# Attention scores of two heads issued together, in the four 64x64 quadrants of TensorE's array

**Profiler page.** How to read it: one execution, slowest core, us unless ns; L and a number is a source line. 1 busy time by engine, 2 the same in 40 slices (tenths; PEclk the granted TensorE clock), 3 DMA queues, 4 the chain that set the end, 5 groups by cost and what they waited for, 6 DMA issues and landing times.

```text
span 602.0 us, 7668 instructions; the slowest of 8 cores (599.0 to 602.0 us)
## 1 busy us (share of the span) xinstructions
PE 581.2 (97%) x3308; PEld 423.9 (70%) x3308; DVE 275.1 (46%) x350; ACT 171.7 (29%) x233; POOL 105.6 (18%) x64
## 2 busy tenths in 40 slices
PE   7799999999999999999999999999999999999994
PEld 6578888888888888888888887447677357544441
DVE  3847555345353454444434524874961433032213
ACT  5544222132122322222214212852124322222111
POOL 3599995000000000000000000005910000000000
PEclk8889999999999999999999999999999999999998
DMA  7995223232242322422213224695299999999992
GB/s 215 312 324 157 70 94 117 71 127 83 75 135 70 108 102 71 139 71 88 88 36 125 85 73 136 191 317 164 72 293 297 293 347 340 345 342 343 325 341 65
DMA packets 18164, 106.08 MB, mean 176 GB/s; under 512 B 2769, under 2 KB 3921, under 8 KB 6098
## 3 DMA queue, kind: packets, MB, share of 16 engines
q1 hardware_dynamic: 18128, 105.59, 54.1%
q10 hardware_dynamic: 2, 0.00, 0.0%
HBM read 105.32 MB, written 0.26 MB: 175 GB/s over the span
## 4 chain that ended last, share of the span: by engine, by line
PE 87%; DMA 7%; DVE 3%; issue 1%; ACT 0%; SPq 0%; DVEq 0%; ACTq 0%
PE bank L1205 23%; PE bank L1206 22%; PE bank L1207 22%; PE bank L1219 10%; PE bank L1213 7%; DMA w_raw<-in_weights 5%; PE bank L1256 3%; DMA hT<-in_xT 2%; DVE n_lo L833 1%; DVE w_lo L1177 1%; PE bank L1272 0%; PE bank L1278 0%; DVE o_r L829 0%; DVE h_own L914 0%; DVE mixed_mem L966 0%
## 5 line engine op out<-in xcount | busy, mean ns | idle before, releaser
L1205 PE MATMUL bank<-n_hi,w_hi 128*128 128x512 f32 x384 | 152.8, 398 | 6.2 <-DVE w_lo L1177 6.2
L1206 PE MATMUL bank<-n_lo,w_hi 128*128 128x512 f32 x384 | 151.5, 395 | 0.0
L1207 PE MATMUL bank<-n_hi,w_lo 128*128 128x512 f32 x384 | 151.1, 393 | 0.0
L817 DVE TENSOR_TENSOR w_lo<-w_raw,w_hi 128x2048 fp32r<-128x2048 f32 (+1 forms) x37 | 84.3, 2280 | 35.0 <-ACT w_hi L477 35.0
L1205 PEld LDWEIGHTS bank<-n_hi,w_hi 128*128 128x128 f32 x384 | 73.2, 191 | 25.1 <-issue 6.6
L477 ACT ACTIVATE w_hi<-w_raw 128x2048 fp32r<-128x2048 f32 (+1 forms) x37 | 68.7, 1859 | 71.9 <-PE bank L1207 66.5
L1207 PEld LDWEIGHTS bank<-n_hi,w_lo 128*128 128x128 f32 x384 | 73.3, 191 | 15.7
L1206 PEld LDWEIGHTS bank<-n_lo,w_hi 128*128 128x128 f32 x384 | 73.1, 190 | 15.3 <-issue 0.2
L1205 PE MATMUL bank<-h_hi,w_hi 128*128 128x512 f32 x176 | 68.6, 390 | 1.7 <-issue 1.7
L1207 PE MATMUL bank<-h_hi,w_lo 128*128 128x512 f32 x176 | 68.5, 389 | 0.0
L1206 PE MATMUL bank<-h_lo,w_hi 128*128 128x512 f32 x176 | 68.5, 389 | 0.0
(11 more groups left out here) (200 smaller groups left out, 570.3 us busy)
## 6 DMA issues: line engine op xcount, KB each, us to landing
w_raw<-in_weights SPq DMA_DIRECT2D x94, 1024.0 KB, 13.5
hT<-in_xT SPq DMA_DIRECT2D x4, 512.0 KB, 8.7
w_raw<-in_weights SPq DMA_DIRECT2D x4, 256.0 KB, 9.9
memT_raw<-in_memT SPq DMA_DIRECT2D x1, 1024.0 KB, 27.1
w_raw<-in_weights SPq DMA_DIRECT2D x2, 512.0 KB, 4.2
mem_raw<-in_mem SPq DMA_DIRECT2D x1, 1024.0 KB, 11.7
const<-in_constants SPq DMA_DIRECT2D x1, 352.5 KB, 15.4
out_yT<-y SPq DMA_DIRECT2D x1, 256.0 KB, 2.6
```

What stands on the lines that cost most here:

```text
L817: dve.tensor_tensor(w_lo[s][:, 0:w], w_raw[s][:, 0:w], w_hi[HI_SLOT[n]][:, 0:w].bitcast(F32), ALU.subtract).then_inc(w_lo_dve, 1)
L1205: pe.matmul(dst, w[0], x[0], start=first, stop=False)
L1206: pe.matmul(dst, w[0], x[1], start=False, stop=False)
L1207: return pe.matmul(dst, w[1], x[0], start=False, stop=last)
```

**Timings so far.**

| what | before |
|---|---|
| time, median of 3 | 604.51 us (603.78 to 645.03) |
| the profiled execution | 603.77 us, span 602.0 us on the slowest core |
| spans of the 8 cores | 599.0 to 602.0 us, granted clock 0.987 to 0.989 |
| busy: PE, DVE, ACT, POOL | 581.2 us (97%), 275.1 us (46%), 171.7 us (29%), 105.6 us (18%) |
| mean of the DMA over the span | 176 GB/s |
| chain that ended last | PE 87%, DMA 7%, DVE 3% |

**Computes.**

```python
def differential_attention(q1, q2, k1, k2, v, lam):
    seq = q1.shape[1]
    scale = DA_HEAD_DIM ** -0.5            # head dim 64, 4 heads of two queries and two keys each
    outs = []
    for i in range(seq // Q_BLOCK):
        lo, hi = i * Q_BLOCK, (i + 1) * Q_BLOCK
        mask = jnp.arange(lo, hi)[:, None] >= jnp.arange(hi)[None, :]
        s1 = jnp.einsum("bqhd,bkhd->bhqk", q1[:, lo:hi], k1[:, :hi]).astype(jnp.float32) * scale
        s2 = jnp.einsum("bqhd,bkhd->bhqk", q2[:, lo:hi], k2[:, :hi]).astype(jnp.float32) * scale
        p1 = jax.nn.softmax(jnp.where(mask, s1, NEG_INF), axis=-1)
        p2 = jax.nn.softmax(jnp.where(mask, s2, NEG_INF), axis=-1)
        a = (p1 - lam * p2).astype(v.dtype)
        outs.append(jnp.einsum("bhqk,bkhd->bqhd", a, v[:, :hi]))
    return jnp.concatenate(outs, axis=1)
```

**Change tried.** The queries of the two softmaxes of a head are no longer laid out in a block-diagonal tile of 128 columns with zeros between; they stand one above the other in 64 columns. Each score product becomes a matmul over 64 partitions into 64 columns. Four of them (two heads, two softmaxes) go to the four different quadrants, first for the cosine part, then for the sine part. The odd head of a pair has its two softmaxes in exchanged halves of the partitions, so there is a second column of signs for it. The scores of heads 0 and 1 are issued after the first half of the second key tile, those of heads 2 and 3 after the first token block of the values; before, there was one head after each of these four steps: the second half of the first key tile, both halves of the second, and the first token block of the values. VectorE's order is changed to suit.

```diff
@@ -270,7 +270,8 @@
         top[0] += 4 * KB
 
         op_a = at("op_a", top[0], [P, DC, OWN])
-        qd_cos, qd_sin = more("qd_cos", [P, HEADS, 2 * OWN]), more("qd_sin", [P, HEADS, 2 * OWN])
+        qd_cos, qd_sin = more("qd_cos", [P, HEADS, OWN]), more("qd_sin", [P, HEADS, OWN])
+        top[0] += 2 * KB
         h_own = more("h_own", [P, DC, OWN])
         op_b = at("op_b", top[0], [P, DC, OWN])
         fold = at("fold", top[0], [P, HEADS, OWN])
@@ -302,7 +303,7 @@
         fold_1, ident = const[:, FOLD0:FOLD0 + OWN], const[:, IDENT0:IDENT0 + P]
         inv_freq, rope_sign = par[:, ROPE:ROPE + 1], par[:, ROPE + 1:ROPE + 2]
         lam_in = par[0:HD, LAM:LAM + 4]
-        eps, lam_exp, sign = small[:, 0:1], small[:, 1:3], small[:, 3:4]
+        eps, lam_exp, sign = small[:, 0:1], small[:, 1:3], small[:, 40:42]
         da_gain, r_col = small[:, 4:5], small[:, 8:12]
         keep_r, table_in = small[:, 5:6], small[:, 6:7]
         neg_max, row_sum, inverse, weight = small[:, 12:16], small[:, 16:20], small[:, 20:24], small[:, 24:28]
@@ -739,9 +740,7 @@
         def _(pool):
             pool.memset(ones[:, :], 1.0).then_inc(consts_set, 1)
             pool.memset(eps, EPS).then_inc(consts_set, 1)
-            pool.memset(qd_cos[:, :, :], 0.0).then_inc(consts_set, 1)
-            pool.memset(qd_sin[:, :, :], 0.0).then_inc(consts_set, 1)
-            pool.memset(sign[0:HD, :], 1.0).then_inc(sign_set, 1)
+            pool.memset(sign[:, :], 1.0).then_inc(sign_set, 1)
 
             steps = [0]
 
@@ -860,14 +859,9 @@
                 for m, (turn, ang) in enumerate(((0, ang_c), (1, ang_s), (0, ang_s), (1, ang_c))):
                     dve.tensor_tensor(q_part[:, m, :, :], by_head(bank[:, 0, turn * M:(turn + 1) * M]),
                                       each(ang[:, OWN0:T], HEADS), ALU.mult).then_inc(q_parts, 1)
-                dve.wait_ge(consts_set, 4)
                 dve.wait_ge(q_parts, 4)
-                for a in range(2):
-                    part, cols = slice(a * HD, (a + 1) * HD), slice(a * OWN, (a + 1) * OWN)
-                    dve.tensor_tensor(qd_cos[part, :, cols], q_part[part, 0, :, :], q_part[part, 1, :, :],
-                                      ALU.add).then_inc(q_set, 1)
-                    dve.tensor_tensor(qd_sin[part, :, cols], q_part[part, 2, :, :], q_part[part, 3, :, :],
-                                      ALU.subtract).then_inc(q_set, 1)
+                dve.tensor_tensor(qd_cos[:, :, :], q_part[:, 0, :, :], q_part[:, 1, :, :], ALU.add).then_inc(q_set, 1)
+                dve.tensor_tensor(qd_sin[:, :, :], q_part[:, 2, :, :], q_part[:, 3, :, :], ALU.subtract).then_inc(q_set, 1)
 
             def maximum(h):
                 dve.wait_ge(scores_done, h + 1)
@@ -878,7 +872,7 @@
 
                 dve.wait_ge(exp_done, h + 1)
                 step(dve.reciprocal(inverse[:, h:h + 1], row_sum[:, h:h + 1]))
-                step(dve.tensor_tensor(weight[:, h:h + 1], inverse[:, h:h + 1], sign, ALU.mult))
+                step(dve.tensor_tensor(weight[:, h:h + 1], inverse[:, h:h + 1], sign[:, h % 2:h % 2 + 1], ALU.mult))
                 dve.tensor_scalar(fold[:, h, :], fold_1, weight[:, h:h + 1], None, ALU.mult).then_inc(fold_set, 1)
 
             def aT_copy(h):
@@ -1008,8 +1002,12 @@
                                       ALU.subtract).then_inc(h_lo_done, 1)
                     if i == 0:
                         dve.wait_ge(lam_exped, 1)
-                        dve.scalar_tensor_tensor(out=sign[HD:P, :], in0=lam_exp[HD:P, 1:2], scalar=-LAMBDA_INIT,
-                                                 in1=lam_exp[HD:P, 0:1], op0=ALU.add, op1=ALU.subtract).then_inc(sign_set, 1)
+                        dve.wait_ge(sign_set, 1)
+                        for odd in range(2):
+                            part = slice((1 - odd) * HD, (2 - odd) * HD)
+                            dve.scalar_tensor_tensor(out=sign[part, odd:odd + 1], in0=lam_exp[part, 1:2],
+                                                     scalar=-LAMBDA_INIT, in1=lam_exp[part, 0:1], op0=ALU.add,
+                                                     op1=ALU.subtract).then_inc(sign_set, 1)
                         dve.tensor_scalar(da_gain, par[:, DA_G:DA_G + 1], 1.0 - LAMBDA_INIT, None,
                                           ALU.mult).then_inc(sign_set, 1)
                 elif kind == "down1":
@@ -1060,14 +1058,14 @@
                     dve.wait_ge(w_used, n + 1)
                     keys(1)
                 elif kind == "k":
-                    maximum(0)
                     sum_taps(0)
-                    dve.wait_ge(sign_set, 3)
-                    fold_weights(0)
                     dve.wait_ge(k_summed, 2)
                     keys(2)
+                    maximum(0)
+                    maximum(1)
                     sum_taps(1)
-                    maximum(1)
+                    dve.wait_ge(sign_set, 4)
+                    fold_weights(0)
                     fold_weights(1)
                     sum_taps(2)
                     dve.wait_ge(w_used, n + 1)
@@ -1076,8 +1074,8 @@
                     sum_taps(3)
                     maximum(2)
                     maximum(3)
+                    sum_taps(4)
                     fold_weights(2)
-                    sum_taps(4)
                     sum_taps(5)
                     aT_copy(1)
                     fold_weights(3)
@@ -1294,11 +1292,18 @@
                     last = in_halves(bank[:, 1, c * CW:(c + 1) * CW], u_rows[:, c * P:(c + 1) * P], ident[:, P - CW:P])
                 last.then_inc(u_turned, 1)
 
-            def scores(h):
-                pe.wait_ge(q_set, 4)
-                pe.wait_ge(keys_set, 2 * h + 2)
-                in_halves(bank[:, 4 + h, :], qd_cos[:, h, :], k_cos[:, h, :], True, False)
-                in_halves(bank[:, 4 + h, :], qd_sin[:, h, :], k_sin[:, h, :], False, True).then_inc(scores_done, 1)
+            def scores(p):
+
+                pe.wait_ge(q_set, 2)
+                pe.wait_ge(keys_set, 4 * p + 4)
+                for q, k in ((qd_cos, k_cos), (qd_sin, k_sin)):
+                    for odd in range(2):
+                        for a in range(2):
+                            h, part = 2 * p + odd, slice(a * HD, (a + 1) * HD)
+                            to = (a + odd) % 2 * OWN
+                            last = pe.matmul(bank[to:to + OWN, 4 + h, :], q[part, h, :], k[part, h, :],
+                                             start=q is qd_cos, stop=q is qd_sin)
+                last.then_inc(scores_done, 2)
 
             def fold_probs(h):
 
@@ -1443,9 +1448,8 @@
                             last = product(bank[:, 4 + 2 * i + j, :], w_cols(n, k * 2 * P + j * P),
                                            (n_hi[:, k, :], n_lo[:, k, :]), k == 0, k == DC - 1)
                         last.then_inc(w_used if j else k_summed, 1)
-                        scores_after = 2 * i + j - 1
-                        if scores_after >= 0:
-                            scores(scores_after)
+                        if i == 1 and j == 0:
+                            scores(0)
                 elif kind == "v":
                     for t in range(TT):
                         if i == 0 and t == 0:
@@ -1462,7 +1466,7 @@
                             last.then_inc(v_summed, 1)
                         if i == 0:
                             if t == 0:
-                                scores(3)
+                                scores(1)
                             fold_probs(t)
                         elif t == 0:
                             pe.wait_ge(conv_biased, 1)
```

**Outcome.** About level: a run takes 0.26% more time than it did.

The time is 606.47 us (median of 9), against 604.51 us before. The ratio is 1.0026, with a 95% interval of 1.0015 to 1.0037: the change made the kernel slower by about 1.6 us. In some executions some cores had a lower mean granted clock (0.94 in place of 0.99) and took some per cent longer; every ratio here compares only executions without such a difference between the cores, so it is not the quotient of the medians. The span of the profiled execution is 602.8 us on its slowest core.

A forecast was written before the change was run, and what follows sets the result against it. The prediction took TensorE as the bound at 417 to 440 us, with VectorE supplying its keys: 4.1 us less TensorE work, cut by the key wait to 1.4 us, so 604.5 - 1.4 = 603.1 us, range 600.8 to 605.2 us.

The forecast's parts named there:

- the removed breaks: In TensorE's key and value products, two of four interruptions by scores go, 2.05 us each with refill: 4.1 us less work.
- the quadrants to work at once: In the score matmuls on TensorE, a break with two heads costs what one with one head did, 2.05 us.
- brought TensorE to the last scores about 4 us earlier: TensorE's arrival at the last scores moves from about 437.4 us to 433.3 us.
- most of this is lost because VectorE's keys are not ready: Before the second pair, TensorE waits some 2.7 us for the last keys, leaving a gain of 1.4 us.
- VectorE's idle 0.84 us: Ahead of the last keys only this idle time goes, so they are ready at about 436.0 us instead of 436.85.
- the price of the pair behind the wait: Score matmuls of the second pair of heads on TensorE, taken to cost what one head did, 1.87 us.
- matmuls on upper and lower rows that do not overlap: Rival at the second pair: 1.87 us more, total about 605.0 us, or 606 with badly hit folds; no separate chance.
- what the stage gains or loses reaches the end through the stream of weights: At the kernel's end, weight buffers come free with the last scores, about 1.4 us earlier; about 1.4 us arrives.

**Why the prediction was wrong in its direction.**

The main cause of the outcome: putting the last two heads together makes TensorE need the last keys earlier than VectorE can have them. TensorE waits 3.89 us for them, which swallows nearly all that the quadrants and the removed breaks had gained, and then runs the second pair of heads at half clock, 3.64 us in place of 1.95 us, which is the loss. With the last keys moved ahead of one fold and one tap sum in VectorE's program, and nothing else changed, both vanish and the kernel takes 0.9932 (0.9908 to 0.9956) of the time before, in place of 1.0026.

Point by point. The stage is the time from the rotation of head 1's keys to the first value product behind the first fold, 22.22 us before and 23.74 us after.

- The prediction took the quadrants to work at once, so that two heads cost what one did. Right: to the start of the next product a pair takes 1.88 us in quadrants and 3.58 us without. The Trainium skill, page "TensorEngine Tiling (Array Packing)", section "Tiling Modes", lists the 64x64 mode as four tiles that work independently; the trace agrees.
- It took two of the four breaks away and so brought TensorE to the last scores about 4 us earlier. Right: it is free from 433.0 us, where it was at them at 437.4 us before.
- It said that most of this is lost because VectorE's keys are not ready. Right in kind. The step that was mis-sized is when they are ready: 436.0 us was forecast, from VectorE's idle 0.84 us being taken away, and they came at 436.8 us. The idle time went, but three slow operations of the two folds, which now stand behind one another, took longer beside GpSimd's instructions of 2.9 us: 0.83 + 2.82 + 2.66 us, against 0.93 + 2.79 + 1.64 us before. So the second pair began about 0.4 us earlier in the stage than the last head had, not 1.4 us, and TensorE waited 3.89 us, not 2.7 us.
- The step that failed, and turned the sign, is the price of the pair behind the wait. It was entered at 1.87 us, the price at full clock. After 3.89 us without work the granted clock was 0.50 and the pair took 3.64 us. With idle products of 3.96 us in that wait, the clock stayed at 1.00, the pair took 1.95 us, and the stage was 22.04 us: 1.70 us shorter than after the change, though more work was done, and 0.2 us shorter than before. So without the half clock the stage would not have become longer. The prediction had seen the wait and left out what it does to the engine that waits.
- The sum of the stage, with the measured terms: the pair starts 0.4 us earlier; it takes 1.8 us more than the last head did; the fold behind it takes 0.1 us more. That is 1.5 us, and the time rose by 0.0026 x 604.5 = 1.6 us.
- It gave, as the way to a slower kernel, matmuls on upper and lower rows that do not overlap. That is not what happened: a pair behind no wait took 1.88 us. That this rival was given 605.0 to 606 us, close to the measured 606.47 us, is luck: it too adds the time of one head to the second pair, for another reason.
- It said that what the stage gains or loses reaches the end through the stream of weights. Right: with the stage 4.14 us shorter than before the time was 4.1 us shorter, and the wait for weights near the end was 32.0 to 32.8 us in the chains of before, of after and of the kernel with the keys first. The stream starts later or earlier with the stage, since its next buffers come free with the last scores: the load that waits for them was issued at 439.3 us before, at 440.6 us after and at 434.5 us with the keys first.

The order of the heads alone, without quadrants, already made the stage 23.63 us long on a core whose clock stayed at 1.00 behind a wait of 2.21 us, as long as with them. The quadrants' 1.6 us in the first pair only lengthened the wait, from 2.21 to 3.89 us, and their 1.6 us in the second pair was lost to the clock.

**What to carry to other kernels.**

Work taken off the busiest engine counts only up to the next operand that it waits for; before fusing two late steps, look up when the engine that feeds the second one has its last input ready, and move that input ahead of work that nobody awaits yet. A new wait on TensorE has a second price: what comes behind it may run at half clock, so beside a wait of a few microseconds enter up to the doubled time of the work behind it, here 3.64 us in place of 1.95 us. Where the wait can't be removed, idle products can hold the clock, here for 1.7 us of the stage; that only brought the kernel back to about the time before (ratio 1.0004, interval 0.9973 to 1.0034), while moving the keys ahead gained 4.1 us.

**What the runs showed of the hardware that was not expected.**

- A wait of 3.86 to 3.89 us was followed by a lower clock on all eight cores after the change; in the kernel with the order alone, without quadrants, a wait of 2.21 us was followed by it on one of two cores and not on the other. That stage was 25.28 us on the one and 23.63 us on the other, so the same short wait can cost nothing or about 1.7 us. What decides between the two is not shown.
- VectorE products on one column of numbers, 0.16 us alone, took up to 2.66 us beside GpSimd's, and ended within 0.05 us of a GpSimd instruction; a reciprocal of one column, with a single input, took 0.15 us beside the same one. Three slow operations in a row took 6.31 us here and 5.36 us with the keys of another head between them, so how VectorE's small work is spread in its program moves its other results by about a microsecond.
